# A mixture-of-experts phase on one core: column-grouped down projection, tile-ordered gather, one scatter per expert in row groups

### What is the reference?

```python
MOE_EXPERTS = 32; MOE_HIDDEN = 256            # D_MODEL = 2048, 256 tokens
def _hier_moe(x, group_w, group_b, expert_w, expert_b, w1, w3, w2):
    ...                                        # top-1 group, top-2 experts in it, gates (256, 32)
    hid = jax.nn.silu(jnp.einsum('td,edf->tef', xt, w1)) * jnp.einsum('td,edf->tef', xt, w3)
    y = jnp.einsum('tef,efd->td', hid * gates[..., None], w2)
    return y.reshape(b, s, d)
...
x = x + _hier_moe(_rms_norm(x, norm2_w[l]), ...)
return _rms_norm(x, final_norm_w)
```

### What does the change do?

1. `down(b)` runs its 8 matmuls over four column groups: column block c of the output goes to partitions 32c..32c+31 of one bank (3), with c as the inner loop. ACT copies the one bank to `YS` (128x512).
2. Each expert is scattered by itself: block n of `YS` (32 partitions) against the expert's gated one-hot table `SGR`, copied four times along the partitions, so that four matmuls with 32 contraction rows each sit in four row groups and write four banks. One half of the tokens (a=0) goes between `up` and `hidden` of the next expert, the other (a=1) before its `down`. DVE adds four banks at once (128x2048) to `X`.
3. `XS` is written in tile order (L1432, a strided read of `X`), so gather weights are contiguous.
4. One-hot tables are built for one quad at a time (`slots`, `gates`), and two transposes an expert replace the 16 up front. The gathered bank is multiplied in one 128x512 instruction.
5. SP waits on `up_mm` and `dn_mm` directly; `XQ`, `WU`, `WD` and their buffer counts are as before. `UP`, `HD` have one buffer in place of two.

```diff
-        XS = view(16, TT, D)
+        XS = view(16, TT, K, P)
...
-                    sp.wait_ge(wu_free[s], use)
+                    sp.wait_ge(up_mm, done)
                     load_up(e, s)
-                    sp.wait_ge(wd_free[s], use)
+                    sp.wait_ge(dn_mm, done)
                     load_down(e, s)
...
+            def gather(c, bk):
+
+                for kk in range(4):
+                    for a in range(TT):
+                        last = mm(bank[bk][:, kk * P:(kk + 1) * P], XS[:, a, 4 * c + kk, :], PSQ[:, a, :],
+                                  start=(a == 0), stop=(a == TT - 1), skip_group_check=True)
+                last.then_inc(g_mm, 1)
+
+            def scatter(b, a, b0):
+
+                for n in range(4):
+                    q = slice(32 * n, 32 * n + 32)
+                    last = mm(bank[b0 + n][:], SGR[b % 2][q, a * P:(a + 1) * P], YS[q, :], start=True, stop=True)
+                last.then_inc(sc_mm, 1)
...
-                    for n in range(4):
-                        for f in range(2):
-                            last = mm(bank[3 + n][32 * b:32 * b + 32, :], HD[s][:, f, :], WD[s][:, f, n * 512:(n + 1) * 512],
+                    for f in range(2):
+                        for c in range(4):
+                            last = mm(bank[3][32 * c:32 * c + 32, :], HD[:, f, :], WD[s][:, f, c * 512:(c + 1) * 512],
                                       start=(f == 0), stop=(f == 1), skip_group_check=True)
...
+                for b in range(4):
+                    n = r * NE + i * 4 + b
+                    older = b > 0 or not (isinstance(i, int) and i == 0)
+                    up(b, n)
+                    if older:
+                        pe.wait_ge(ys_ok, n)
+                        pe.wait_ge(sg_ok, n)
+                        if not (first and b == 1):
+                            pe.wait_ge(sc_ok, n * 2 - 2)
+                        scatter(b + 3, 0, 4)
+                    hidden(b, n)
+                    if ahead:
+                        pe.wait_ge(psq_ok, r * 8 + i + 2)
+                        pe.wait_ge(g_ok, r * 32 + i * 4 + (4 + b))
+                        gather(b, 1)
+                    if older:
+                        pe.wait_ge(sc_ok, n * 2 - 1)
+                        scatter(b + 3, 1, 4)
+                    down(b, n)
...
+            def scattered(count, a, b0):
+
+                eng.wait_ge(sc_mm, count)
+                tt(X[:, a], X[:, a], banks[:, b0 * 512:(b0 + 4) * 512], ADD).then_inc(x_sum, 1)
+                eng.wait_ge(x_sum, count)
+                eng.sem_inc(sc_ok, 1)
...
+                gates(r, i, r * 33 + i * 4 + 4)
+                if ahead:
+                    slots(r, i + 1, r * 33 + i * 4 + 6)
                 for b in range(4):
+                    n = r * NE + i * 4 + b
+                    older = b > 0 or not start
+                    if older:
+                        scattered(n * 2 - 1, 0, 4)
+                    eng.wait_ge(gs_ok, n + 1)
+                    tt(HD.rearrange("p f s -> p (f s)"), GS, bank[2][:, 64:128], MUL).then_inc(hd_ok, 1)
                     if ahead:
+                        gathered(r * 32 + i * 4 + (5 + b), b, XN4, 1)
+                    if ahead and b == 3:
+
+                        eng.wait_ge(up_mm, n + 1)
+                        eng.wait_ge(g_ok, r * 32 + i * 4 + 8)
+                        v.tensor_copy(XQ, XN4).then_inc(xq_ok, 1)
+                    if older:
+                        scattered(n * 2, 1, 4)
```

More of the change, by code:

```diff
@@ L96, in trunk @@
         flag = ctx.enter_context(nc.sbuf_tensor("flag", [P, 1], I32))
-        bank = [ctx.enter_context(nc.psum_tensor(f"bank{i}", [P, 512], F32)) for i in range(8)]
+        banks = ctx.enter_context(nc.psum_tensor("banks", [P, 8 * 512], F32))
+        bank = [banks[:, i * 512:(i + 1) * 512] for i in range(8)]
         def view(kb, *shape):
@@ L780, in up, with hidden @@
[L780 to L784, removed]
-                        pe.wait_ge(hd_ok, r * NE + i * 4 + b)
+                def hidden(b, n):
+                    if not (first and b == 0):
+                        pe.wait_ge(hd_ok, n)
+                        pe.wait_ge(sg_ok, n)
+                    pe.wait_ge(pgq_ok, r * 8 + i + 1)
+                    for a in range(TT):
+                        nc.tensor.transpose(bank[2][:, P + a * P:P + (a + 1) * P], PGQ[:, a, b * P:(b + 1) * P], ident)
+                    pe.wait_ge(up_sb, n + 1)
@@ L852, in experts @@
             def experts(r):
[L853 removed]
+                pe.wait_ge(psq_ok, r * 8 + 1)
                 for c in range(4):
[L855 to L864 removed]
@@ L865, in experts @@
-                with pe.Fori(0, 7) as i:
+                    gather(c, 4 + c)
+                quad_of_experts(r, 0, True)
+                with pe.Fori(1, 7) as i:
                     quad_of_experts(r, i, True)
                 quad_of_experts(r, 7, False)
+                pe.wait_ge(ys_ok, r * NE + NE)
+                pe.wait_ge(sg_ok, r * NE + NE)
+                pe.wait_ge(hd_ok, r * NE + NE)
+                pe.wait_ge(sc_ok, r * 64 + 62)
+                scatter(3, 0, 4)
+                scatter(3, 1, 0)
@@ new lines, in gathered, with slots @@
+            def gathered(count, c, dst, bk):
+                eng.wait_ge(g_mm, count)
+                tt(dst[:, 4 * c:4 * c + 4, :], bank[bk].rearrange("p (k s) -> p k s", k=4), wide(norm2[:, 4 * c:4 * c + 4], P), MUL).then_inc(g_ok, 1)
+            def slots(r, i, steps):
+                es = slice(i * 4, i * 4 + 4) if isinstance(i, int) else bass.ds(i * 4, 4)
+                for a in range(TT):
+                    ins = tt(PSQ[:, a].rearrange("p (e s) -> p e s", e=4), over(iota, 4), wide(posm[:, a, es], TOPC), EQ)
+                    ins.then_inc(p_step, 1)
+                eng.wait_ge(p_step, steps)
+                eng.sem_inc(psq_ok, 1)
```

223 lines of the change are left out of this document (62 added, 161 removed).

### What does the profiler show before the change?

One profiled execution on the slowest core, in us unless ns is written; L12 is line 12 of the kernel. 1 busy time (PEld: TensorE's weight loads), 2 busy tenths in 40 slices (PEclk: granted clock), 3 DMA queues, 4 the chain that ended last, 5 costly groups with the idle time before them and its releaser, 6 DMA issues.

```text
span 1630.1 us, 19019 instructions
## 1 busy us (share of the span) xinstructions
PE 1474.0 (90%) x8210; PEld 1075.9 (66%) x8210; DVE 501.8 (31%) x875; ACT 194.7 (12%) x317; POOL 56.3 (3%) x49
## 2 busy tenths in 40 slices
PE   5999999999999899998879977999999999999975
PEld 4888888888888798978844446545444544545431
DVE  7220037058234643433460044020202121221204
ACT  0000222113010321121000001000101010100000
POOL 0000000000000031320000000000000000000000
PEclk9989999999999697979989977999999999999998
DMA  9441434344441000000047510878877879797881
GB/s 298 155 155 52 142 117 155 119 139 155 142 126 42 0 1 1 1 1 1 1 184 308 236 52 0 340 302 352 331 323 309 354 298 391 295 386 287 357 335 53
DMA packets 90491, 297.43 MB, mean 182 GB/s; under 512 B 4704, under 2 KB 70496, under 8 KB 70976
## 3 DMA queue, kind: packets, MB, share of 16 engines
q1 hardware_dynamic: 90432, 296.57, 47.9%
HBM read 294.46 MB, written 2.10 MB: 182 GB/s over the span
## 4 chain that ended last, share of the span: by engine, by line
PE 79%; DMA 9%; DVE 8%; issue 2%; ACT 2%; SPq 0%; DVEq 0%; PEldq 0%; ACTq 0%
PE bank L404 20%; PE bank L798 10%; DMA mem<-w 8%; PE bank L705 6%; PE bank L776 6%; PE bank L848 5%; PE bank L397 5%; PE bank L835 4%; PE bank L603 3%; PE bank L611 2%; PE bank L419 2%; PE bank L610 2%; PE bank L788 2%; PE bank L655 1%; PE bank L435 1%
## 5 line engine op out<-in xcount | busy, mean ns | idle before, releaser
L404 PE MATMUL bank<-mem 128*128 128x256 f32 x1664 | 361.1, 379 | 0.0
L404 PEld LDWEIGHTS bank<-mem 128*128 128x128 f32 x1664 | 316.1, 190 | 43.6 <-issue 1.4
L798 PE MATMUL bank<-mem 128*32 128x512 f32 x512 | 228.4, 600 | 2.3 <-DVE mem L1505 2.3
L798 PEld LDWEIGHTS bank<-mem 128*32 128x32 f32 x512 | 54.3, 111 | 151.4 <-issue 145.7
L776 PE MATMUL bank<-mem 128*32 128x256 f32 x2048 | 122.7, 390 | 31.9 <-DMA mem<-w 17.1
L776 PEld LDWEIGHTS bank<-mem 128*32 128x32 f32 x2048 | 85.0, 111 | 78.5 <-issue 33.8
L848 PE MATMUL bank<-mem 128*128 (+1 forms) x512 | 119.1, 390 | 1.9 <-DVEq L1537 1.9
L705 PE MATMUL bank<-mem 128*128 128x512 f32 x256 | 113.3, 605 | 4.2 <-DMA mem<-w_out 4.2
L848 PEld LDWEIGHTS bank<-mem 128*128 128x128 f32 x512 | 114.0, 311 | 2.0 <-DVEq L1537 2.0
L1505 DVE TENSOR_TENSOR mem<-mem,bank 128x64 f32<-128x64 f32 x32 | 7.1, 221 | 345.0 <-ACT mem L1055 345.0
L705 PEld LDWEIGHTS bank<-mem 128*128 128x128 f32 x256 | 49.7, 195 | 66.5 <-issue 66.5
(11 more groups left out here) (286 smaller groups left out, 1320.8 us busy)
## 6 DMA issues: line engine op xcount, KB each, us to landing
mem<-w SPq DMA_DIRECT2D x96, 2048.0 KB, 11.9
mem<-w_in SPq DMA_DIRECT2D x32, 2048.0 KB, 8.7
mem<-w_out SPq DMA_DIRECT2D x16, 1024.0 KB, 10.6
mem<-x SPq DMA_DIRECT2D x2, 1024.0 KB, 6.0
mem<-x SPq DMA_DIRECT2D x1, 2048.0 KB, 11.5
out<-mem SPq DMA_DIRECT2D x2, 1024.0 KB, 4.0
mem<-lora SPq DMA_DIRECT2D x1, 1536.0 KB, 13.0
mem<-consts SPq DMA_DIRECT2D x1, 1220.0 KB, 14.2
```

Source lines behind the costliest of these rows:

```text
L404: last = mm(bank[b][:, c * T:(c + 1) * T], RING[b][:, k, c * P:(c + 1) * P], HT[:, k, :], start=(k == 0), stop=(k == K - 1), skip_group_ch ...
L798: last = mm(bank[3 + n][32 * b:32 * b + 32, :], HD[s][:, f, :], WD[s][:, f, n * 512:(n + 1) * 512], start=(f == 0), stop=(f == 1), skip_gr ...
```

### What were the times without the change?

| | us |
|---|---|
| timed runs, median (lowest) | 1639.53 (1633.74) |
| span of the profiled execution | 1630.1 |
| PE busy in it | 1474.0 (90%) |
| DVE busy / ACT busy | 501.8 / 194.7 |
| HBM read | 294.46 MB |

### Faster or slower?

New time over old: 0.916, so faster.

The changed kernel takes **1500.05 us** (median of four runs, 1492.99 to 1504.03) against 1636.63 us for the kernel before in runs beside it. The ratio is **0.916 (0.913 to 0.920)**. The same kernel again, in six runs, took 1499.20 us, ratio 0.915 (0.913 to 0.917). The profiled execution has a span of 1491.2 us; its own time is 1492.99.

What follows compares the result with a forecast made beforehand. PE was taken as the bound; below 14.77 us an expert, transfers would set the pace. First load 1012.3, plus 438.1 and 3.0, then 18.2 and 14.55, gave a 1486 us span; plus 6, 1492 us (range 1470 to 1545).

Steps and rivals of the forecast that it cites:

- Down: Down projection on PE: four overlapping column groups take 1.9 us an expert, bounds 1.9 and 6.85.
- Scatter half: Scatter on PE: one token half of an expert takes 1.1 us in row groups, bounds 0.9 and 3.4.
- Gather and transposes: On PE per expert: contiguous gather weights take 1.9 us in place of 3.73; two transposes take 0.24 us.
- Joins: Gaps between an expert's six stages on PE: 1.0 us allowed within an expert of 12.0 us.
- DVE: DVE's work: 2048-column additions of 2.29 us, 25 us a quad of 59, not delaying second scatter or down.
- Start: Before the loop: strided read of `X` adds 1.0 us, first gather 8.9 us, up(0) starts at 1008.3.
- Transfers: Loop's weight loads: first at 1012.3, at 426 GB/s expert 31's up weights land at 1453.4 us.
- Tail: After the last up weights land: 18.2 us to the final norm at 1471.6, then 14.55 us to the end.
- rival 2: Waits for weights lower PE's clock: one loss an expert gives 14.1 us; 1.2 GHz throughout about 1765; slower, chance 0.04.
- From span to median: Whole-kernel time: 6 us added to the 1486 us span to get the median of timed runs, 1492 us.
- Rival 1: Scatter row groups run one by one: expert 16.6 us, PE stays the bound, 1548 us; chance 0.12 up to 1550.
- Rival 3: Pauses between weight loads persist: at 0.9 of the saturated rate loads take 487 us, result 1540 us; chance 0.10.

Runs made afterwards that it cites:

- the three kernels of the second section: Changed kernel with each down projection computed three times (1504.37 us), five times (1599.23 us, one execution), or loop loads bringing half of each weight (1376.78 us).
- after again: The changed kernel, unaltered, run once more in six runs: 1499.20 us, ratio 0.915.
- `down` three times: The changed kernel with each down projection computed three times over, same result: 1504.37 us, ratio 0.917.
- the gather alone: The kernel before with only `XS` put in tile order, so the gather's weights are contiguous: 1606.97 us, ratio 0.981.
- the down alone: The kernel before with only the down matmuls rotated over four column groups: 1548.01 us, ratio 0.947.

### Why was the prediction right, point by point?

The forecast was 1492 us (1470 to 1545), the result 1500; the span was forecast at 1486 and measured at 1491.2. The mechanism, PE falling below the transfers, is shown by the three kernels of the second section. Its terms:

- **Down**: 1.9 forecast, 1.92 measured. Up's overlap of 3.7 carried over to 512 columns.
- **Scatter half**: 1.1 forecast, 1.14 with its tail, 1.08 start to start.
- **Gather and transposes**: 1.9 and 0.24 forecast, 2.03 (1.96 start to start) and 0.27 measured.
- **Joins**: this term failed. I allowed 1.0 us for six changes of stage and counted `up` and `hidden` whole; the records of one stage start inside the tail of the stage before, and the expert is 10.57 us, not 12.0. It cost the forecast nothing, since both lie under 14.77, but the slack is 4.2 us and not 2.8.
- **DVE**: the addition was put at 2.29 us and takes 2.286 (64 of them). Only in the last quad, which has no gather between the halves, does the second scatter wait for it: 5.1 us in 4 waits. I hadn't treated that case. Since the weights of the next `up` were awaited behind these, only the last one lies on the path. The 6.8 us that the sum has for scatter, hidden, scatter and down of the last expert are given there without their parts; they cover this wait, since with `down` at 1.92 the stretch takes 6.6 us.
- **Start**: the strided read of `X` was put at 1.0 us (bounds 0 and 2.0) and costs 2 x (1.944 - 1.286) = 1.3. The first gather was 8.9 in the forecast and 10.27 here, because the granted clock was 0.50 for its first 6 us, in after again for its first 3 us, where the gather took 8.8. In four of the other kernels it took 8.8 to 9.0, and 10.25 in that with `down` three times. First `up` at 1009.54 instead of 1008.3.
- **Transfers**: first load 1013.46 (1012.3 forecast); last weights 1456.67 (1453.4). Of the 3.3 us late, 1.2 come from the start, and the rates of 390 and 415 GB/s over 1015 to 1020 and 1020 to 1025 us, in place of 426, are worth 0.6; where the other 1.5 go isn't traced. From there the rate is 426, as the earlier trace rows gave it. The Trainium skill, page "DMA: Bandwidth & Descriptors", section "Specifications", has about 358 GB/s for one core; the measured 426 over 360 us of this loop exceed it, and its section "Bandwidth" has 425 for a 16 MB transfer of a core whose neighbour is idle, with which the trace agrees.
- **Tail**: 18.2 us from the landing of the last weights to the final norm forecast, 20.0 measured (1456.67 to 1476.69), then 14.5 (14.55 forecast). Most of the 1.8 us more is the clock: the last `down` took 3.45 us in place of 1.92, as rival 2 had it.

```profile
1465.01 3.45 PE L810 MATMUL banks<-mem 128*32 128x512 f32 x16
...
1469.16 2.00 PE L772 MATMUL banks<-mem 32*128 32x512 f32 x16 [0.70 <-ACT mem L1037]
...
1470.37 4.72 DVE L1485 TENSOR_TENSOR mem<-mem,banks 128x2048 f32<-128x2048 f32 x2 [2.93 <-PE banks L772]
...
1476.69 2.29 DVE L1062 CUSTOM_DVE_ANT_0 mem<-mem 128x2048 f32<-128x2048 f32 x1 [1.26 <-issue]
```

- **From span to median**: the added 6 us was the wrong kind of term. In each execution that has both, the time is 1.8 us above its span (1492.99 and 1491.2; 1499.42 and 1497.6). The rest of the distance is variation between executions, ahead of the expert phase. The stage 600 to 700 us, whose code is untouched, shows it in the profiled executions of after and of after again (of the 14 traces of this case 4 have 0.87 there, and 10 have 0.78 to 0.81):

```profile
600.00:700.00 100.00, 94.24 (x673) 87.08 (x671) 37.22 (x54) 18.53 (x35) 24.58 (x20) 0.87 0.00 1
```

```profile
600.00:700.00 100.00, 95.19 (x637) 88.43 (x635) 37.23 (x54) 17.97 (x35) 23.87 (x20) 0.78 0.00 1
```

At clock 0.78 the loads of the output projection start 7.4 us later (831.66 for 824.24). The profiled executions of before and of after both fell on the quicker side. With 1486 + 1.8 + 7.4 the same sum would have given 1495.

**The rivals.** *Rival 1* (no overlap of row groups) didn't happen, but its price was wrong: 1548 us was forecast by adding durations, and the kernel nearest to it, with all scatters in one row group, took 1733. By the measured halves it would even be 10.57 + 2 x (3.63 - 1.08) = 15.7 us an expert, some 30 us in all. What was missing is the clock, which rival 1 and rival 2 had kept apart. With scatter halves in one row group, a PE without any idle time runs at 0.64 to 0.75; my argument against rival 2, that a slower PE has no more idle time and so recovers, doesn't hold for that kernel. The chances have the same gap: 0.12 for rival 1 "up to 1550" and 0.04 for slower count as separate cases, while that kernel suggests that row groups which fail are by themselves enough to be slower.

*Rival 2* (waits lower the clock) is there in the measure that I had allowed. Four `up`s in a row in the changed kernel (wait in brackets):

```profile
1205.05 5.39 PE L787 MATMUL banks<-mem 128*32 128x256 f32 x64 [3.99 <-DMA mem<-w]
...
1219.81 3.73 PE L787 MATMUL banks<-mem 128*32 128x256 f32 x64 [2.33 <-DMA mem<-w]
...
1234.66 6.37 PE L787 MATMUL banks<-mem 128*32 128x256 f32 x64 [4.08 <-DMA mem<-w]
...
1249.35 3.73 PE L787 MATMUL banks<-mem 128*32 128x256 f32 x64 [1.28 <-DMA mem<-w]
```

They start 14.76, 14.85 and 14.69 us apart, at the pace of the transfers, whatever the clock. After the waits of 4 us `up` is slow, the expert takes 1.7 to 2.6 us longer, so the next wait is shorter, and the next `up` is fast again. It isn't always so: at 1308.40 and 1352.72 an `up` was slow after a wait of only 2.2 and 2.4 us. The lower clock eats only time that PE would have waited. The mean clock of the loop is 0.92; filled up with work (down three times) it is 1.00, and the loop lasts as long. The Trainium skill, page "TensorE: Matmul & The Clock Gate", section "HAM oscillation — how this bites in real kernels", says that a wait for data ahead of each tile can leave every burst at the lower clock; the trace agrees in about every second expert.

*Rival 3* (transfers gain less) didn't happen in the full change, at a share of 1.00 to 1.02 from 1020 to 1460 us. It does in the half-way kernels: 0.86 with the gather alone, 0.96 with the down alone.

### What carries over to other kernels?

When two resources are near each other, price a change by the floor of the second one and not by the work removed from the first: 53 us of gather less were worth 29 us alone and some 6 us on top of the rest, none of them in the loop. Small matmuls belong in different row or column groups in turn: that was worth a factor of 3.4 for the rows and 3.7 for the columns. In the scatter, leaving it out cost not only its own time but the clock of what followed; in the `down` of the kernel before, it cost its own time only. Between kernels, compare stages rather than whole spans of single executions, and add to a span only what separates it from its own time.

### What did the runs show that I had not expected?

- A PE that is busy all the time can lose its clock: 0.64 over 100 us with 100.00 us busy, when 47.2 of them go to matmuls that use 32 rows and 128 columns, one at a time. Why isn't shown. That these matmuls use a quarter of the array can't be the whole reason: so does `down` in the kernel before (128 rows, 32 columns), for 7.05 us at a time and 28 of 75 us of a quad, and the clock of that loop is 0.99. No run varied rows and columns against each other.
- Bound by transfers, PE's clock swings and the kernel keeps its beat: `up`s of 3.73 and of 5.1 to 6.5 us, most often in turn, and starts 14.7 to 14.9 us apart all the same, but for two of 15.5 and the first three, when PE wasn't yet held by the transfers.
- Loop times of four executions of the changed schedule, with PE's work varied by up to 3.4 us an expert, agree within 0.3 us out of 447, while whole times of one kernel spread over 11 us. The tails differ by a microsecond or two with the clock; what varies most lies before the loop.
